# A causal mask folded into the forget-gate biases, with 64 mask columns left per TensorE addition

### Which function is being tuned?

```python
c = jnp.cumsum(logf.astype(jnp.float32), axis=1)
...
s = jnp.einsum('bqhd,bkhd->bhqk', q, k).astype(jnp.float32) * scale
decay = jnp.transpose(cq, (0, 2, 1))[:, :, :, None] - jnp.transpose(ck, (0, 2, 1))[:, :, None, :]
mask = pos_k[None, :] <= pos_q[:, None]
s = jnp.where(mask[None, None], s + decay, NEG_INF)
p = jax.nn.softmax(s, axis=-1)
return jnp.einsum('bhqk,bkhd->bqhd', p.astype(v.dtype), v)
```

### Which lines change?

The host makes a second mask, `wmask`, over the last four key groups, one row of 1024 keys for each of the four query groups of the second half, in which all that no query of a group sees is -1e30. VectorE adds it once, for all heads, to the negated sums of the last 1024 keys; GpSimd's queue stores the result, and the second 1024 biases of each head are loaded from it, each group's row broadcast to that group's 32 partitions. The bias load becomes two DMAs. TensorE still adds the mask in the last two chunks of the second half, but only for the core's own 32 keys of each key group: 2 x 32 columns for 512. The first half's mask stays as it was: the first 1024 biases are loaded plain.

```diff
@@ SyncE's queue
+                    sp.dma_start(wmask[HD:, :, :], wmask_d).then_inc(sem("wmask_loaded"), 16)
                 if i == 14:
 
-                    sp.wait_ge(sem("ncum_stored"), 16 * 3)
+                    sp.wait_ge(sem("ncum_stored"), 16 * 4)
                     src = ncum_d[:, SEQ:].rearrange("h (o k) -> h o k", o=1).to_broadcast([HEADS, OWN_S, SK])
                     sp.dma_start(nck_s[:, :], src).then_inc(sem("nck_s_loaded"), 16)
...
-                sp.dma_start(score_at(h, 1), ncum_d[h:h + 1, 0:SEQ].to_broadcast([P, SEQ])).then_inc(sem(f"ncum_loaded{h % 3}"), 16)
+                at, window = score_at(h, 1), wcum_d[h].rearrange("g (o k) -> g o k", o=1).to_broadcast([WIN // GROUP, OWN, WIN])
+                sp.dma_start(at[:, 0:SEQ - WIN], ncum_d[h:h + 1, 0:SEQ - WIN].to_broadcast([P, SEQ - WIN])).then_inc(sem(f"ncum_loaded{h % 3}"), 16)
+                sp.dma_start(at[:, SEQ - WIN:], window).then_inc(sem(f"ncum_loaded{h % 3}"), 16)
@@ GpSimd's queue
+            pool.wait_ge(sem("wcum_done"), 1)
+            pool.dma_start(wcum_d.rearrange("h g (b k) -> b h g k", k=P), wcum[HD:, :, :]).then_inc(sem("ncum_stored"), 16)
@@ VectorE
+                if i == 8:
+                    dve.wait_ge(sem("ncum_out"), 1)
+                    dve.wait_ge(sem("wmask_loaded"), 16)
+                    dve.tensor_tensor(wcum[HD:, :, :], ncum_t[HD:, 0:1, :].to_broadcast([HD, WIN // GROUP, P]), wmask[HD:, :, :], ALU.add).then_inc(sem("wcum_done"), 1)
...
-                dve.wait_ge(sem(f"ncum_loaded{h % 3}"), 16 * (h // 3 + 1))
+                dve.wait_ge(sem(f"ncum_loaded{h % 3}"), 32 * (h // 3 + 1))
@@ TensorE
-                b, k_h, masked = S_BANK[n % 3], k_hl[h % 3], a == 0 or c >= 2
+                b, k_h = S_BANK[n % 3], k_hl[h % 3]
                 pe.matmul(b[:, :], qz_hi[:, h, rows], k_h[:, cols], start=True, stop=False)
-                if masked:
-                    pe.matmul(b[:, :], ident_r[:, :], mask_r[:, 512 * (c % 2):512 * (c % 2 + 1)], start=False, stop=False)
+                if a == 0:
+                    pe.matmul(b[:, :], ident_r[:, :], mask_r[:, cols], start=False, stop=False)
+                elif c >= 2:
+                    own_keys, own_masks = (x.rearrange("p (g k) -> p g k", k=GROUP)[:, :, 0:OWN] for x in (b[:, :], mask_r[:, 512 * (c - 2):512 * (c - 1)]))
+                    pe.matmul(own_keys, ident_r[:, :], own_masks, start=False, stop=False)
                 pe.matmul(b[:, :], qz_lo[:, h, rows], k_h[:, cols], start=False, stop=True).then_inc(sem("scored"), 1)
```

More of the change, by code:

```diff
@@ L103, in build_program @@
     mask_s_d = inp("mask_s", [SQ, DEC])
+    wmask_d = inp("wmask", [HD, WIN // GROUP, P])
     fold_d = inp("fold", [P, HD])
@@ L116, in build_program @@
     ncum_d = nc.dram_tensor("ncum_scratch", [HEADS, SEQ + SK], F32, kind="Internal").ap()
+    wcum_d = nc.dram_tensor("wcum_scratch", [HEADS, WIN // GROUP, WIN], F32, kind="Internal").ap()
     khi_d, klo_d = (nc.dram_tensor(n, [P, PAIRS, SEQ], F32, kind="Internal").ap() for n in ("khi_scratch", "klo_scratch"))
@@ L221, in build_program @@
         nck_s = r.take("nck_s", [SQ, SK])
+        wmask = Region(r.at, AD * 4).take("wmask_c", [P, WIN // GROUP, P])
         diag = r.take("diag_s", [SQ, AD])
@@ L251, in build_program @@
         r = Region(at_tri, 6 * P * 4)
+        wcum = Region(at_tri, AD * 4).take("wcum_s", [P, WIN // GROUP, P])
         att_s = r.take("att_s", [OWN_S, AD])
@@ L1664 @@
         mask = np.where(seen, np.float32(0), np.float32(NEG))
+        wmask = np.zeros((WIN // P, HEADS, WIN // GROUP, P), np.float32)
+        for b in range(WIN // P):
+            for g in range(WIN // GROUP):
+                if b // 2 == g:
+                    rest = order[b % 2 * P:(b % 2 + 1) * P]
+                    wmask[b, :, g] = np.where(rest >= (c + 1) * OWN, np.float32(NEG), np.float32(0))
+                elif b // 2 > g:
+                    wmask[b, :, g] = NEG
         mask_s = np.where(order_s[None] <= c * OWN_S + np.arange(OWN_S)[:, None], np.float32(0), np.float32(NEG))
@@ L1672 @@
             xc=np.ascontiguousarray(mine.reshape(N, KB, P).transpose(2, 1, 0)),
-            par=np.ascontiguousarray(par), tri=tri, mask=mask, mask_s=np.ascontiguousarray(np.tile(mask_s, (HEADS, 1)))))
+            par=np.ascontiguousarray(par), tri=tri, mask=mask, wmask=wmask.reshape(HD, WIN // GROUP, P), mask_s=np.ascontiguousarray(np.tile(mask_s, (HEADS, 1)))))
     nc = bacc.Bacc("TRN2", target_bir_lowering=False, num_devices=1)
```

### What does the profiler show before the change?

One profiled execution on the slowest core, in us unless ns is written; L12 is line 12 of the kernel. 1 busy time (PEld: TensorE's weight loads), 2 busy tenths in 40 slices (PEclk: granted clock), 3 DMA queues, 4 the chain that ended last, 5 costly groups with the idle time before them and its releaser, 6 DMA issues.

```text
span 602.4 us, 10218 instructions; the slowest of 8 cores (595.0 to 602.4 us)
## 1 busy us (share of the span) xinstructions
PE 576.1 (96%) x4064; PEld 553.4 (92%) x4064; DVE 307.7 (51%) x630; ACT 301.7 (50%) x536; POOL 43.0 (7%) x65
## 2 busy tenths in 40 slices
PE   6988999999999999999899997999999999999997
PEld 6988999999999998986688877999999999999996
DVE  3523533321421347852788976655976664443322
ACT  3735424323522459342767684744976563533411
POOL 0040000000000021110100000322000000000100
PEclk8999899999999999999899997999999999999999
DMA  8864555456455279573987635532675556466402
GB/s 230 274 184 108 160 169 177 131 171 204 115 160 146 62 203 257 185 165 95 252 244 191 199 141 194 179 121 71 224 230 176 180 184 197 143 199 206 153 1 72
DMA packets 43895, 101.72 MB, mean 169 GB/s; under 512 B 5700, under 2 KB 23268, under 8 KB 41544
## 3 DMA queue, kind: packets, MB, share of 16 engines
q1 hardware_dynamic: 42792, 99.61, 54.9%
q0 software_dynamic: 768, 1.18, 0.7%
q10 hardware_dynamic: 288, 0.27, 0.1%
HBM read 90.40 MB, written 10.65 MB: 168 GB/s over the span
## 4 chain that ended last, share of the span: by engine, by line
PE 82%; ACT 6%; DVE 5%; DMA 5%; issue 2%; SPq 0%; ACTq 0%; DVEq 0%
PE bank L1504 33%; PE bank L1257 27%; PE bank L1335 5%; PE bank L1439 4%; PE bank L1453 2%; DMA xt_s<-xt 2%; PE bank L1401 2%; PE bank L1404 2%; DMA par_c<-par 1%; PE bank L1403 1%; PE bank L1269 1%; DMA in_raw<-wt 1%; DVE w_lo L1130 1%; PE bank L1381 1%; ACT qz_hi L722 1%
## 5 line engine op out<-in xcount | busy, mean ns | idle before, releaser
L1130 DVE TENSOR_TENSOR w_lo<-raw,w_hi 128x1024 fp32r<-128x1024 f32 x68 | 83.0, 1234 | 50.0 <-ACT w_hi L786 49.7
L1257 PE MATMUL bank<-wkv_hi,xt_hi 128*128 128x384 f32 (+2 forms) x408 | 89.1, 327 | 5.3 <-DVE wkv_lo L919 3.8
L1257 PE MATMUL bank<-wkv_lo,xt_hi 128*128 128x384 f32 (+2 forms) x408 | 87.4, 323 | 0.0
L1257 PE MATMUL bank<-wkv_hi,xt_lo 128*128 128x384 f32 (+2 forms) x384 | 81.9, 322 | 0.0
L786 ACT ACTIVATE w_hi<-raw 128x1024 fp32r<-128x1024 f32 x68 | 70.9, 1055 | 17.0 <-PE bank L1504 16.1
L1257 PEld LDWEIGHTS bank<-wkv_hi,xt_hi 128*128 128x128 f32 x408 | 69.9, 191 | 5.8 <-DVE wkv_lo L919 4.0
L915 DVE TENSOR_TENSOR xt_lo<-xt_s,xt_hi 128x1024 fp32r<-128x1024 f32 x16 | 19.6, 1226 | 103.1 <-ACT xt_hi L619 103.0
L1257 PEld LDWEIGHTS bank<-wkv_lo,xt_hi 128*128 128x128 f32 x408 | 70.5, 191 | 0.0
L619 ACT ACTIVATE xt_hi<-xt_s 128x1024 fp32r<-128x1024 f32 (+1 forms) x17 | 17.6, 1037 | 103.1 <-PE bank L1257 85.5
L1257 PEld LDWEIGHTS bank<-wkv_hi,xt_lo 128*128 128x128 f32 x384 | 66.2, 191 | 0.0
L1504 PE MATMUL bank<-u_hi,w_hi 128*128 128x264 f32 x256 | 36.2, 284 | 0.5 <-DVE a_relu L1227 0.5
(11 more groups left out here) (272 smaller groups left out, 1001.9 us busy)
## 6 DMA issues: line engine op xcount, KB each, us to landing
raw<-wt SPq DMA_DIRECT2D x68, 512.0 KB, 4.4
xt_s<-xt SPq DMA_DIRECT2D x16, 512.0 KB, 5.7
xn_s<-xn SPq DMA_DIRECT2D x16, 512.0 KB, 4.3
in_raw<-wt SPq DMA_DIRECT2D x16, 512.0 KB, 9.9
wkv_raw<-wkv SPq DMA_DIRECT2D x8, 516.0 KB, 12.7
khi_scratch<-khi SPq DMA_DIRECT2D x16, 256.0 KB, 5.5
klo_scratch<-klo SPq DMA_DIRECT2D x16, 256.0 KB, 5.8
k_hl<-khi_scratch SPq DMA_DIRECT2D x8, 512.0 KB, 7.6
```

The lines of the kernel that those rows point to most:

```text
L1130: dve.tensor_tensor(w_lo[e % W_SLOTS][:, :, :], raw_tile(e)[:, :, :], w_hi[e % W_SLOTS][:, :, :].bitcast(F32), ALU.subtract).then_inc(sem( ...
L1257: mm = pe.matmul(b[c][:, 0:W_CUTS[c + 1] - W_CUTS[c]], x[:, t % X_SLOTS if x is xt_lo else t % 2, k, :], w[:, k, W_CUTS[c]:W_CUTS[c + 1]], ...
```

### How long did it take before?

| | before |
|---|---|
| median of 3 runs | 601.22 us (600.99 to 604.98) |
| the profiled execution | 604.19 us, its slowest core's span 602.4 us |
| spans of the 8 cores | 595.0 to 602.4 us |
| TensorE busy | 576.1 us (96%) |
| VectorE busy | 307.7 us (51%) |
| ScalarE busy | 301.7 us (50%) |
| GpSimd busy | 43.0 us (7%) |
| chain that ended last | PE 82%, ACT 6%, DVE 5%, DMA 5% |
| mean granted clock, slowest core | 0.983 |

### What happened to the run time?

Run time went up by 6.2%.

The change made the kernel slower: 638.93 us, the median of 10 runs (637.49 to 641.0), against 601.46 us before; the ratio is 1.0615, with a 95% interval of 1.0593 to 1.0636. That lies far outside the predicted range.

A forecast was written before the change was run, and what follows sets the result against it. TensorE was taken to bound the head loop; 14 shortened mask additions gave 2.3 us, 2.0 us kept, against 0 to 0.5 us for the additions in the input projections and the split bias loads: 599.3 us, range 596.8 to 602.2 us.

The forecast's parts named there:

- the head biases keep their bytes, in two DMAs for one: Bias loads per head: same bytes in two DMAs; together with the effects in the input projections put at 0 to 0.5 us.
- The gain, forecast at 2.0 us: Attention loop: 14 of 16 shortened mask additions counted, 2.3 us, of which 2.0 us kept because of possible new waits.
- The saving per addition: TensorE in the head loop: 0.23 us between starts becomes 0.065 us per 64-column matmul, giving back about 0.165 us.
- TensorE sets the pace: Loop over the heads: TensorE busy throughout a 20 us stretch, VectorE for 17.36 us, ScalarE for 13.38 us.
- new waits of a few tenths of a microsecond: Head loop: VectorE goes from 87% to about 90% of the loop, so a few tenths may turn into waits.
- VectorE's addition was put at 0.6 us: Input projections: VectorE's new operation on 512 elements, estimated at 0.6 us, should be hidden by an idle gap.
- the 5 forecast: Input projections: the sample's bias load waits for all four stores and comes some 5 us later, with about that much room.
- The gap behind the addition: Input projections: 3.31 us in which VectorE has nothing to do, expected to hide its new operation.
- The way that was named for the time to end on the slower side: Late sample biases push ScalarE's exponential ahead of the last input tiles; TensorE runs dry 3 to 4 us, about 603 us.

### Why was the prediction wrong?

Forecast were 599.3 us and a time within 1% of before; measured were 638.93 us, 6% more.

**The main cause, which the prediction did not see: the new bias load runs on 4 of the 16 DMA engines.** The step that failed was "the head biases keep their bytes, in two DMAs for one", priced at 0 to 0.5 us. The bytes did stay; the layout did not. The second 1024 biases came in one DMA over 4 groups of 32 partitions. While nothing was issued behind it the DMA engines were busy 0.26 of the time at 72 GB/s; the kernel before loaded its biases at 0.95 to 1.02 and 385 to 410 GB/s. On the profiled cores a head came every 12.9 us for 9.3, and on all eight the attention loop took 115 to 122 us for 84 to 86, which on the slowest core is the whole loss. With the same masked data loaded by four DMAs of 32 partitions the kernel took 605.98 us; with plain biases over 128 partitions in their place, which leaves that mask out, 604.33 us; with two DMAs of 2 groups, the engines were busy 0.13 of the time, a head took 19.2 us, and the kernel took 671.4 us. So the first dimension of the access pattern was the cause; the rows of 4 KB where there had been 8 KB, and the longer chain of stores ahead of the sample's biases, unchanged in the plain and the four-DMA kernels, were not.

The Trainium skill, DMA: Bandwidth & Descriptors, says in "Why a DMA increments its semaphore by 16 and not by 1" that the number of engines is the largest one up to 16 that divides the outermost sizes, and in "Rules for kernel authors" that an outermost dimension below 16 confines the DMA to at most that many. The traces agree, with 0.26 busy for 4 groups and 0.13 for 2.

**The gain, forecast at 2.0 us, is not there.** With the masked half loaded by four DMAs per head, 64 mask columns gave 605.98 us and 512 columns 606.18 us. Two steps failed. The saving per addition was put at 0.165 us and is 0.11 us (14 of them would be 1.5 us, not 2.3): the short matmul's successor starts 0.03 us behind it, but the one after that only 0.31 us later, where it was 0.22 us. And "TensorE sets the pace" was read from a TensorE busy for 20.00 of 20 us. With the mask cut it was busy 9.11 us of a head's 9.30, stood 0.19 us for VectorE's remainder of the weights (the low part that VectorE splits off), and the head still took 9.31 us (9.31 to 9.33 us on all eight cores, for 9.31 to 9.32 before). A matmul engine that is busy throughout had another engine at its heels. With the same four DMAs and 512 columns the chain of a head that ended last was TensorE's alone; with 64 it ran for some 6 of 9.3 us over ScalarE and VectorE, both shortened additions fell in that time, and what TensorE gained it gave back waiting. The prediction had named new waits of a few tenths of a microsecond; they took the whole gain.

**The work ahead of the loop was read rightly.** VectorE's addition was put at 0.6 us and took 0.69; the sample's biases came later, so that VectorE's work on them moved from 260.87 to 266.65 us on the profiled cores, and there waited 4.30 us; 1.4 us of the difference is the offset of the two cores, so that some 4.4 are left of the 5 forecast. The gap behind the addition, 3.31 us before, is 2.98 us. VectorE's timeline after, around the sample's scores:

```profile
255.84 0.69 DVE L1100 TENSOR_TENSOR wcum_s<-ncum_t,wmask_c 64x512 f32<-64x512 f32 x1
...
266.65 0.45 DVE L1107 CUSTOM_DVE_ANT_0 nck_s<-bank,nck_s 64x288 f32<-64x288 f32 x1 [4.30 <-POOL nck_s L591]
```

The first scores still began at 278.0 to 285.8 us on the eight cores, for 277.8 to 284.2 before. The way that was named for the time to end on the slower side, TensorE running dry for 3 to 4 us behind that delay and a time of about 603 us, is not what happened.

**Still open:** why the kernel with four DMAs per head is 0.8% above the kernel before, 4.7 us, and the one with plain biases 0.3%, 1.9 us. With four DMAs the excess lies at the start of the loop on most cores: seven of eight have TensorE wait 0.6 to 3.8 us for a key load there, with plain biases five wait 0.5 to 2.5 us, and in the kernel before none does. Over a head of the loop the DMA engines are busy 1.03 of the time at 219 GB/s with four DMAs, 0.92 at 225 with plain biases, and 0.84 at 227 before. That points at loads that cost the engines more time for the same bytes, but no run isolated it.

### What carries over to other kernels?

Before a DMA is priced by its bytes, look at the first dimension of its access pattern: a broadcast that gives groups of partitions different rows puts the number of groups first, and here, with 4 and with 2, that number was how many engines worked. Split it into one DMA per group, or keep 128 partitions first, and check the DMA share while it runs: 0.26 with a consumer waiting was the sign here. And an engine busy for all of a stretch is no proof that shortening its work shortens the stretch; ask how far behind the next engine in the loop is.

### What did the runs show that was not expected?

A backed-up load also holds the queue that issues. With two DMAs of 2 groups per head SyncE, which issues one of them in about 0.54 us elsewhere, stood 9.08 us over two:

```profile
281.39 5.57 SPq L490 DMA_DIRECT2D score_c<-ncum_scratch  x1
...
287.00 9.08 SPq L492 DMA_DIRECT2D score_c<-wcum_scratch  x2
```

TensorE pays a second time for such a stall: in the changed kernel it stood idle for 3.43 us up to 374.54 us, and then had a granted clock of 0.50, 1.2 of 2.4 GHz, up to 380 us. A DMA engine's pace was not fixed either, by estimates from the rates above: 4 engines moved 72 GB/s, 18 each, 2 moved about 52, 26 each, and all 16 about 400, 25 each.
